# RWKV-7 hybrid step on eight cores: row-half order of the masked products, and a reordered last stage

## The chip, the cores and the metric

The kernel runs on the 8 cores of one Trainium2 chip (two dies of four cores) as one program without traffic between cores. The time is the device time of the slowest core, in microseconds (us); a kernel's time is the median of several executions. One execution is also profiled, and the profile shown is that of its slowest core, core 2. Engines are named as in the profile: PE is TensorE (PEld its weight loads), DVE is VectorE, ACT is ScalarE, POOL is GpSimd, SP is the engine that issues the DMAs. GB/s is what a core's DMA queues moved.

## The reference

One layer of a decoder. With `xn = rmsnorm(x)` and `p = xn @ w_in`, it computes

```
s   = s*decay_t + (s @ -kk_t) outer (kk_t*a_t) + v_t outer k_t      # per head, 12 heads of 64 x 64, token by token
m   = sigmoid(gA) * (groupnorm(s @ r)... @ w_branch_rwkv) + sigmoid(gB) * (pool(u) @ w_branch_pool)
x   = x + rmsnorm(m @ w_out) * g_mix_post
h   = rmsnorm(x) * g_ffn_pre                                         # 1024 wide
x   = x + rmsnorm((silu(h @ W_gate) * (h @ W_up)) @ w_ffn_out) * g_ffn_post      # 2816 wide
```

for a prompt of 2048 tokens and 8 short sequences of 8 tokens, in float32. The outputs are the tokens' `x` and the final states.

## The kernel before

Three phases follow one another on every core. Phase a projects all tokens. Phase b runs the recurrence over the whole prompt on every core, in 16 blocks of 128 tokens, and then one block of 8 sample tokens (17 blocks `t`); only the core's own last two prompt blocks and the sample block also produce outputs ("full" blocks, `full(t)`). Phase c takes the core's own 264 tokens (`TO`) through the branches, `w_out` and the FFN.

Feature-major tiles have 128 partitions, so two heads of 64 lie in one tile: even heads in rows 0 to 63, odd heads in rows 64 to 127 (`q_(h)`).

**A block of phase b.** PE forms for each head the masked products of `be` and `ke` with `ar` (L1135 to L1151) into the banks `pA`, `pA`, `pB`, `pB` of the steps `h % 4`. A plain block does it in 6 steps of 4 matmuls (two heads' worth per step, all four in one row half), a full block in 12 steps of 2 matmuls. Each step raises `ah`; DVE waits for it at L917, copies the product under a mask into `lT` and `m3` (L920/L921, L925/L926) and raises `am`, which PE awaits before it writes that bank again four steps later. Between step 3 and step 4 of a plain block stands `solve` (L1328, 12 matmuls); in a full block `attend` (L1336 to L1338) stands ahead of each of the steps 4 to 9. After each group of four heads DVE adds the identity (`ph`, L932). POOL makes `tt16` for the groups 0 and 1 from it (`first_level`, L685), DVE that of group 2 (L936), and PE transposes groups 0 and 1 (L1174), runs `states` (L1349, L1350) and transposes group 2. Six levels of paired products follow (L1282, L1294, L1300 with DVE L955 between), each waiting for the one before.

**Phase c.** Weights come in 76 slabs of 128 output columns. For each, SP loads `wraw` (`NRAW` = 4 buffers, reloaded after the slab's `wl`), ACT rounds it to `wh` (`hi_w`, L1481) and DVE takes the rest `wl = wraw - wh` (`lo_w`, L1525) into one of `NSPLIT` = 3 buffers; each product is then three matmuls (`split3`, L63 to L65: hi*hi, hi*lo, lo*hi). Slabs 0 to 7 are the branches, each gated by DVE (L1568 to L1574), 8 to 15 `w_out`, 16 to 59 the FFN's first matrix (22 pairs: gate half into `pa`, up half into `pb`), 60 to 75 the second. All engines run in hand-written program order, and `done(i)` semaphores tie them.

A norm is: ACT squares (L1489, L1503), DVE adds the eight into `acc` (L1536), PE sums over partitions (L1621), DVE and POOL form the power (L1542, L1473), DVE a diagonal (L1546), PE spreads it to a row `prow` (L1625). After `w_out` this happens twice in a row with nothing for PE in between:

```
mean_row(0)                 # norm of y
residual(0, gpost)          # y *= gain*row (L1553); x += y (L1557), both on DVE, 8 chunks
...                         # squares of x
mean_row(1)                 # norm of x
for c in range(KB):         # mf = x*gain*row (L1588); ACT hi part (L1506); DVE lo part (L1590)
```

and only then PE starts FFN slab 0, chunk by chunk, as `hl_done` comes.

## Time and profile before

| what | value |
|---|---|
| median of 3 runs | 1692.78 us (1687.45 to 1693.79) |
| profiled execution, its own time | 1690.14 us |
| span of its slowest core, from first to last instruction | 1688.3 us |
| spans of the other cores | 1662.8 to 1687.2 us |
| PE busy over the span | 1449.0 us (86%) |
| DVE, ACT, POOL busy | 1015.8, 667.7, 387.7 us |

The share of busy PE is a mean over stages with different limits, so the stages are read apart: times in the timeline are us from the span's start. Phase c begins at about 1377. In a timeline row the first number is the start, the second how long the merged instructions took, `xN` how many were merged (a float32 matmul leaves two records), and the brackets give the engine's idle time just before and what ended it.

### The profile page before, as it was taken

The page shows a single profiled execution, that of the slowest core. Times are in us where ns is not written, and L with a number is a line of the kernel's source. Part 1 is how long each engine was busy: PE and PEld are TensorE (multiplying, and loading weights), DVE is VectorE, ACT ScalarE, POOL GpSimd, SP SyncE. Part 2 cuts the span into 40 slices and gives each one's busy share as a digit, 9 for nine tenths or more (in the row PEclk, how much of TensorE's full clock was granted, in tenths as well). Part 3 has the DMA queues.
Part 4 walks back from the last instruction along what each step waited for, and adds up shares of the span by engine and source line. Part 5 has one row for each costly group of instructions (what it writes and reads, how often), then busy time and mean ns, then how long its engine had stood idle before and what let it go on. Part 6 is the DMA issues. An engine that isn't in the chain of part 4 may idle for free. (4 is left out here: it accounts for less than half of the span.)

```text
span 1688.3 us, 31516 instructions; the slowest of 8 cores (1662.8 to 1688.3 us)
## 1 busy us (share of the span) xinstructions
PE 1449.0 (86%) x12857; PEld 1326.8 (79%) x12857; DVE 1015.8 (60%) x2006; ACT 667.7 (40%) x1266; POOL 387.7 (23%) x298
## 2 busy tenths in 40 slices
PE   6989999999488889888898888988778738599996
PEld 6989999999477777777777777776667428599996
DVE  5745555793367766777777776776552126655544
ACT  4111101232255555666655555564251103344441
POOL 2000000473123332323333332332422210000000
PEclk8989999999689999999999999999985559799998
DMA  5522122274400000000000000110000136245551
GB/s 171 179 70 73 55 69 72 81 194 116 114 14 21 22 22 22 22 22 2 22 22 22 22 22 22 32 35 3 6 26 2 31 107 230 87 141 184 191 193 55
DMA packets 87917, 117.88 MB, mean 70 GB/s; under 512 B 15392, under 2 KB 71200, under 8 KB 87648
## 3 DMA queue, kind: packets, MB, share of 16 engines
q1 hardware_dynamic: 87776, 115.88, 22.7%
q8 instruction: 104, 1.70, 0.4%
q14 instruction: 37, 0.30, 0.1%
HBM read 95.09 MB, written 20.77 MB: 69 GB/s over the span
## 5 line engine op out<-in xcount | busy, mean ns | idle before, releaser
L63 PE MATMUL a_pp<-a_xh,a_wh 128*128 128x384 f32 (+2 forms) x824 | 265.4, 322 | 13.6 <-DVE a_wl L182 10.6
L64 PE MATMUL a_pp<-a_xl,a_wh 128*128 128x384 f32 (+2 forms) x824 | 263.7, 320 | 0.0
L65 PE MATMUL a_pp<-a_xh,a_wl 128*128 128x384 f32 (+2 forms) x824 | 263.7, 320 | 0.0
L955 DVE TENSOR_TENSOR b_x<-b_pB,b_lvl 128x512 f16<-128x512 f32 (+1 forms) x246 | 157.7, 674 | 72.8 <-PE b_pB L1282 71.3
L63 PEld LDWEIGHTS a_pp<-a_xh,a_wh 128*128 128x128 f32 x824 | 160.6, 195 | 14.6 <-issue 11.3
L64 PEld LDWEIGHTS a_pp<-a_xl,a_wh 128*128 128x128 f32 x824 | 160.6, 195 | 0.0
L65 PEld LDWEIGHTS a_pp<-a_xh,a_wl 128*128 128x128 f32 x824 | 160.2, 194 | 0.0
L1525 DVE TENSOR_TENSOR c_wl<-c_wraw,c_wh 128x1024 fp32r<-128x1024 f32 (+1 forms) x76 | 99.5, 1310 | 87.8 <-ACT c_wh L1481 87.8
L1282 PE MATMUL b_pB<-b_t,b_ph 128*128 128x128 f16 (+1 forms) x984 | 92.2, 218 | 46.9 <-DVE b_x L955 25.3
L1282 PEld LDWEIGHTS b_pB<-b_t,b_ph 128*128 128x128 f16 (+1 forms) x984 | 59.2, 96 | 75.7 <-DVE b_x L955 38.9
L785 ACT ACTIVATE b_t<-b_pA 128x512 f16<-128x512 f32 (+1 forms) x147 | 80.9, 550 | 68.7 <-PE b_pA L1294 65.4
L785 ACT ACTIVATE b_t<-b_pC 128x512 f16<-128x512 f32 (+1 forms) x147 | 85.3, 580 | 57.1 <-PE b_pC L1294 57.1
L1481 ACT ACTIVATE c_wh<-c_wraw 128x1024 fp32r<-128x1024 f32 (+1 forms) x76 | 85.1, 1119 | 33.6 <-DMA c_wraw<-in_w_branch 19.7
L364 DVE SCALAR_TENSOR_TENSOR a_out<-a_dif,a_mu,a_raw 128x384 f32<-128x384 f32 (+2 forms) x85 | 76.1, 895 | 28.0 <-DMA s_fm<-a_out 19.8
L182 POOL TENSOR_TENSOR a_wl<-a_wraw,a_wh 128x1024 fp32r<-128x1024 f32 x29 | 72.4, 2514 | 50.0 <-ACT a_wh L178 50.0
L716 POOL TENSOR_TENSOR b_rn<-b_rn,b_mhalf 128x12 f32<-128x12 f32 (+1 forms) x17 | 38.5, 2267 | 192.1 <-DVE b_rn L994 192.1
L685 POOL TENSOR_TENSOR b_tt<-b_ph,b_w 128x512 f16<-128x512 f16 (+1 forms) x34 | 37.6, 1108 | 146.2 <-DVE b_ph L932 146.2
L1473 POOL TENSOR_TENSOR c_rstd<-c_rstd,c_mhalf 128x3 f32<-128x3 f32 x3 | 2.6, 852 | 294.8 <-DVE c_rstd L1542 294.8
L852 ACT ACTIVATE b_xu<-b_pD 128x768 f32<-128x768 f32 (+1 forms) x34 | 27.5, 810 | 103.6 <-PE b_pD L1328 72.7
L249 POOL TENSOR_TENSOR a_rstd<-a_rstd,a_mhalf 128x3 f32<-128x3 f32 x6 | 5.9, 991 | 271.0 <-DVE a_rstd L321 271.0
L178 ACT ACTIVATE a_wh<-a_wraw 128x1024 fp32r<-128x1024 f32 x38 | 39.4, 1055 | 72.3 <-DMA a_wraw<-in_w_in 63.6
L974 DVE TENSOR_TENSOR b_x<-b_pB,b_ident 128x512 f16<-128x512 f32 (+1 forms) x51 | 33.3, 661 | 57.2 <-PE b_pB L1309 57.1
(274 smaller groups left out, 4138.2 us busy)
## 6 DMA issues: line engine op xcount, KB each, us to landing
c_wraw<-in_w_ffn_in SPq DMA_DIRECT2D x44, 512.0 KB, 3.5
a_wraw<-in_w_in SPq DMA_DIRECT2D x38, 512.0 KB, 4.6
b_fm<-s_fm SPq DMA_DIRECT2D x14, 832.0 KB, 5.7
c_wraw<-in_w_ffn_out SPq DMA_DIRECT2D x16, 704.0 KB, 4.6
s_fm<-a_out SPq DMA_DIRECT2D x52, 192.0 KB, 1.9
a_xraw<-in_xT SPq DMA_DIRECT2D x16, 384.0 KB, 5.8
s_fm<-a_out SPq DMA_DIRECT2D x33, 128.0 KB, 1.7
c_wraw<-in_w_branch SPq DMA_DIRECT2D x8, 512.0 KB, 10.6
```

Source lines behind the costliest of these rows:

```text
L63: pe.matmul(out, lhs[0], rhs[0], start=first, stop=False)
L64: pe.matmul(out, lhs[0], rhs[1], start=False, stop=False)
L65: return pe.matmul(out, lhs[1], rhs[0], start=False, stop=last)
L178: act.activation(slot(i)[0], wraw[:, i % NWRAW], ACT.Copy).then_inc(wh_done, 1)
L182: eng.tensor_tensor(slot(i)[1], wraw[:, i % NWRAW], slot(i)[0].bitcast(F32), ALU.subtract).then_inc(sem, 1)
L364: dve.scalar_tensor_tensor(out[:, b, 0:w], dif[:, 0:w], mu[:, s:s + 1], raw[:, b, 1:1 + w], ALU.mult, ALU.add).then_inc(mixed_done, 1)
L716: pool.tensor_tensor(rn[0:n, 1], rn[0:n, 0], mhalf[0:n], ALU.pow).then_inc(S["rn"], 1)
L785: act.activation(dst, src, ACT.Copy).then_inc(S["tc"], 1)
L955: dve.tensor_tensor(x16[0:n, hs, 0:n], bank(pB, g % 2, n), lb, ALU.mult).then_inc(S["xm"], 1)
L1282: mm = pe.matmul(o[0:n, 0:n], ph[0:n, k, 0:n], t16[0:n, k, 0:n], start=True, stop=True)
L1481: act.activation(wh[:, i % NSPLIT, 0:width(i)], wraw[:, i % NRAW, 0:width(i)], ACT.Copy).then_inc(wh_done, 1)
L1525: dve.tensor_tensor(wl[:, i % NSPLIT, 0:width(i)], wraw[:, i % NRAW, 0:width(i)], wh[:, i % NSPLIT, 0:width(i)].bitcast(F32), ALU.subtract ...
```

## The change

Three edits.

1. **Phase b.** The loop over masked products goes by pairs of heads, `h0` and `h0 + 1`: each matmul of the even head (rows 0 to 63) is followed by the same matmul of the odd head (rows 64 to 127). The waits of the pair stand ahead of it: for `am` of step `h0 - 3` (before: `h - 4` for each step), and the four heads of `attend` ahead of a pair rather than two ahead of each step.
2. **Phase c, weights.** `NSPLIT` is 5 instead of 3; in the gated stage ACT splits slab `c + 5` before `mT`'s hi part rather than after, DVE takes its `wl` before `mT`'s lo part rather than after; in the FFN both splits also stand ahead.
3. **Phase c, norms.** POOL adds the residual `x += y`. The FFN gets `h` without its norm: `hT` is the split of `x * gffn` (ACT L1529 and DVE L1584 of the changed kernel), so it starts while the squares of `x` are still summed (ACT `sq8`, two folding adds on DVE). PE sums them behind FFN slab 1 and spreads the row behind slab 2; DVE keeps the row in `row1` and multiplies both halves of each FFN pair by it (`zf`, `mf`), two DVE instructions more per pair. `hT` lies in `o`, `sq8` in `gate`. ACT runs one small Silu ahead of the stage.

```
-                    for h in range(steps(t)):
-                        if h == (2 if full(t) else 1):
+                    for h0 in range(0, steps(t), 2):
+                        if h0 == (2 if full(t) else 0):
                             pe.wait_ge(S["kets"], done(t))
...
-                            attend(u2, range(2 * h - 8, 2 * h - 6), n2)
-                        if h >= 4:
-                            pe.wait_ge(S["am"], done(step0(t) + h - 4))
+                            attend(u2, range(2 * h0 - 8, 2 * h0 - 4), n2)
+                        if h0 >= 4:
+                            pe.wait_ge(S["am"], done(step0(t) + h0 - 3))
...
                             for w, keys in enumerate((be, ke)):
                                 for i in range(2):
-                                    b = h // 2 * 2 + i
-                                    mm = pe.matmul(p[:, (2 * w + i) * P:(2 * w + i + 1) * P], keys[q_(h), b], ar[q_(h), u, b, 0], start=True, stop=True)
-                        mm.then_inc(S["ah"], 1)
+                                    b = h0 // 2 * 2 + i
+                                    for h, p in pair_of_heads:
+                                        mm = pe.matmul(p[:, (2 * w + i) * P:(2 * w + i + 1) * P], keys[q_(h), b], ar[q_(h), u, b, 0], start=True, stop=True)
+                                        if w == i == 1:
+                                            mm.then_inc(S["ah"], 1)
...
-NRAW, NSPLIT = 4, 3
+NRAW, NSPLIT = 4, 5
...
+            def add_residual(r):                                  # POOL
+                for c in range(KB):
+                    pool.wait_ge(yn_done, done(KB * r + c))
+                    pool.tensor_tensor(x[:, c], x[:, c], y[:, c], ALU.add).then_inc(x1_done, 1)
...
             for c in range(KB):                                   # ACT
                 act.wait_ge(x1_done, done(c))
-                act.wait_ge(acc_done, done(KB + c - 2))
-                act.activation(sq[:, c % 2], x[:, c], ACT.Square).then_inc(sq_done, 1)
-            for c in range(KB):
-                act.wait_ge(hf_done, done(c))
-                act.activation(hT[:, c, 0], mf[:, c % 2], ACT.Copy).then_inc(hh_done, 1)
+                act.activation(hT[:, c, 0], x[:, c], ACT.Copy, scale=gffn[:, c:c + 1]).then_inc(hh_done, 1)
+                act.activation(sq8[:, c], x[:, c], ACT.Square).then_inc(xsq_done, 1)
...
+            def lo_h(c):                                          # DVE
+                dve.wait_ge(hh_done, done(c))
+                dve.scalar_tensor_tensor(hT[:, c, 1], x[:, c], gffn[:, c:c + 1], hT[:, c, 0].bitcast(F32), ALU.mult, ALU.subtract).then_inc(hl_done, 1)
...
             for f in range(FB):                                   # DVE
+                dve.wait_ge(slab_done, done(FFN0 + 2 * f))
+                dve.wait_ge(silu_done, done(f - 2))
+                dve.tensor_tensor(zf[:, f % 2], pa[:, f % 2, 0:TO], row1[:], ALU.mult).then_inc(z_done, 1)
                 lo_w(FFN0 + 2 * f + NSPLIT)
                 dve.wait_ge(slab_done, done(FFN0 + 2 * f + 1))
+                dve.tensor_tensor(mf[:, f % 2], pb[:, f % 2, 0:TO], row1[:], ALU.mult).then_inc(zu_done, 1)
...
                     product(acc_[:, f % 2, 0:TO], i, hT, range(KB), True, True, hl_done if f == half == 0 else None).then_inc(slab_done, 1)
+                    if (f, half) == (0, 1):
+                        sums(1)
+                    if (f, half) == (1, 0):
+                        spread(1)
```

PE in a plain block of phase b, from the transposes of `be` to the transposes of `tt`, before:

```order
L1095 MATMUL b_pC<-b_ident,b_be 128x128 x6
L1150 MATMUL b_pA<-b_ar,b_be 128x128 x2
L1150 MATMUL b_pA<-b_ar,b_ke 128x128 x2
L1150 MATMUL b_pA<-b_ar,b_be 128x128 x2
L1150 MATMUL b_pA<-b_ar,b_ke 128x128 x2
L1150 MATMUL b_pB<-b_ar,b_be 128x128 x2
L1150 MATMUL b_pB<-b_ar,b_ke 128x128 x2
L1150 MATMUL b_pB<-b_ar,b_be 128x128 x2
L1150 MATMUL b_pB<-b_ar,b_ke 128x128 x2
L1328 MATMUL b_pD<-b_xu,b_tt 128x64 x12
L1150 MATMUL b_pA<-b_ar,b_be 128x128 x2
L1150 MATMUL b_pA<-b_ar,b_ke 128x128 x2
```

and the same place in the changed kernel:

```order
L1095 MATMUL b_pC<-b_ident,b_be 128x128 x6
L1154 MATMUL b_pA<-b_ar,b_be 128x128 x4
L1154 MATMUL b_pA<-b_ar,b_ke 128x128 x4
L1154 MATMUL b_pB<-b_ar,b_be 128x128 x4
L1154 MATMUL b_pB<-b_ar,b_ke 128x128 x4
L1333 MATMUL b_pD<-b_xu,b_tt 128x64 x12
L1154 MATMUL b_pA<-b_ar,b_be 128x128 x4
L1154 MATMUL b_pA<-b_ar,b_ke 128x128 x4
L1179 MATMUL b_pB<-b_ident,b_tt 128x128 x8
```

The matmuls are as many as before; within a row of four they now alternate between the row halves, and nothing else moved past them.

DVE at the start of phase c, from the first splits to the second branch slab, before:

```order
L1525 TENSOR_TENSOR c_wl<-c_wraw,c_wh 128x1024 x3
L1568 TENSOR_TENSOR c_mf<-c_gate,c_pa 128x264
L1569 TENSOR_TENSOR c_bf<-c_gate,c_pb 128x264
L1572 TENSOR_TENSOR c_mf<-c_mf,c_bf 128x264
L1574 TENSOR_TENSOR c_mT<-c_mf,c_mT 128x264
L1525 TENSOR_TENSOR c_wl<-c_wraw,c_wh 128x1024
```

and in the changed kernel:

```order
L1549 TENSOR_TENSOR c_wl<-c_wraw,c_wh 128x1024 x5
L1602 TENSOR_TENSOR c_mf<-c_gate,c_pa 128x264
L1603 TENSOR_TENSOR c_bf<-c_gate,c_pb 128x264
L1606 TENSOR_TENSOR c_mf<-c_mf,c_bf 128x264
L1549 TENSOR_TENSOR c_wl<-c_wraw,c_wh 128x1024
L1609 TENSOR_TENSOR c_mT<-c_mf,c_mT 128x264
```

Five splits instead of three now stand ahead of the first gated product, and each later split ahead of the lo part of `mT`.

DVE between `w_out` and the FFN, from the second norm chunk to the first instruction of the FFN, in the changed kernel (before, each of the eight chunks had L1553, L1536 and L1557 on DVE, then a second norm, then L1588 and L1590):

```order
L1584 SCALAR_TENSOR_TENSOR c_o<-c_x,c_gffn,c_o 128x264
L1579 SCALAR_TENSOR_TENSOR c_y<-c_y,c_gpost,c_prow 128x264
L1584 SCALAR_TENSOR_TENSOR c_o<-c_x,c_gffn,c_o 128x264 x3
L1590 TENSOR_TENSOR c_gate<-c_gate 128x1056
L1590 TENSOR_TENSOR c_gate<-c_gate 128x528
L1566 TENSOR_SCALAR c_rstd<-c_pst 128x1 x2
L1566 TENSOR_SCALAR c_rstd<-c_pst 8x1
L1570 TENSOR_SCALAR c_diag<-c_ident,c_rstd 128x128 x2
L1570 TENSOR_SCALAR c_diag<-c_ident,c_rstd 8x8
L1574 COPY c_row<-c_prow 128x264
L1625 TENSOR_TENSOR c_zf<-c_pa,c_row 128x264
```

The norm of `x` (L1566 to L1574) now stands behind `hT` (L1584, written into `o`) instead of ahead of it.

## Rows read from the trace of the kernel before

**Rows 1.** Windows: busy us (instructions) of PE, PEld, DVE, ACT, POOL; PEclk, DMA share, GB/s

```profile
1448.50:1484.00 35.50, 16.69 (x64) 13.70 (x65) 19.39 (x55) 11.00 (x22) 1.71 (x2) 0.57 0.10 30
1484.00:1668.20 184.20, 184.20 (x1511) 184.20 (x1511) 97.68 (x108) 81.31 (x113) 0.00 (x0) 1.00 0.52 169
```

**Rows 2.** Timeline of PE in one plain block of phase b

```profile
758.99 2.89 PE L1328 MATMUL b_pD<-b_xu,b_tt 128*128 128x64 f32 x24
761.82 0.71 PE L1150 MATMUL b_pA<-b_ar,b_be 64*128 64x128 f32 x4
...
763.46 0.62 PE L1174 MATMUL b_pB<-b_ident,b_tt 128*128 128x128 f16 x8
...
766.65 0.39 PE L1174 MATMUL b_pC<-b_ident,b_tt 128*128 128x128 f16 x4
```

**Rows 3.** Timeline of PE's weight loads there: first loads of steps 0 and 1

```profile
756.25 0.52 PEld L1150 LDWEIGHTS b_pA<-b_ar,b_be 64*128 64x128 f32 x4 [0.17 <-issue]
...
756.80 0.29 PEld L1150 LDWEIGHTS b_pA<-b_ar,b_be 64*128 64x128 f32 x2
```

**Rows 4.** Timeline of DVE and POOL in the same block

```profile
757.45 0.44 DVE L925 COPY_PREDICATED b_lT<-b_mask,b_pA 128x256 f32<-128x256 uint32 x1 [3.43 <-issue]
...
761.91 1.17 POOL L685 TENSOR_TENSOR b_tt<-b_ph,b_w 128x512 f16<-128x512 f16 x1 [0.96 <-DVE b_ph L932]
...
763.03 2.28 POOL L721 TENSOR_TENSOR b_pl<-b_lT,b_ph 128x512 f16<-128x512 f32 x2
763.11 0.44 DVE L925 COPY_PREDICATED b_lT<-b_mask,b_pA 128x256 f32<-128x256 uint32 x1 [1.28 <-PE b_pA L1150]
...
764.60 1.25 DVE L932 TENSOR_TENSOR b_ph<-b_lT,b_ident 128x512 f16<-128x512 f32 x1
```

**Rows 5.** Timeline of a full block (t = 15): PE's masked products

```profile
1204.35 0.70 PE L1144 MATMUL b_pB<-b_ar,b_be 64*128 64x256 f32 x2
...
1206.66 0.70 PE L1144 MATMUL b_pB<-b_ar,b_be 64*128 64x256 f32 x2
...
1211.29 0.48 PE L1144 MATMUL b_pA<-b_ar,b_be 64*128 64x256 f32 x1
1211.31 0.48 PE L1144 MATMUL b_pB<-b_ar,b_be 64*128 64x256 f32 x1
```

**Rows 6.** Gated stage of phase c: timeline of DVE and PE

```profile
1396.34 0.42 DVE L1568 TENSOR_TENSOR c_mf<-c_gate,c_pa 128x264 f32<-128x264 f32 x1
...
1401.67 0.36 PE L63 MATMUL c_pa<-c_o,c_wh 128*128 128x264 f32 x1 [0.40 <-DVE c_mf L1572]
...
1425.80 0.47 PE L63 MATMUL c_py<-c_mT,c_wh 128*128 128x264 f32 x1 [2.87 <-DVE c_mT L1574]
```

**Rows 7.** The page's group of DVE's weight splits (count, busy us, mean ns)

```profile
L1525 DVE TENSOR_TENSOR c_wl<-c_wraw,c_wh 128x1024 fp32r<-128x1024 f32 (+1 forms) x76 | 99.5, 1310 | 87.8 <-ACT c_wh L1481 87.8
```

**Rows 8.** The fifth weight slab: SP's issue, then its DMA (us to landing last)

```profile
1388.78 1.04 SPq L1438 DMA_DIRECT2D c_wraw<-in_w_branch  x1
...
c_wraw<-in_w_branch SPq DMA_DIRECT2D x1, 512.0 KB, 11.0
```

**Rows 9.** From `w_out` to the FFN: timeline of DVE and PE

```profile
1455.07 0.49 DVE L1553 SCALAR_TENSOR_TENSOR c_y<-c_y,c_gpost,c_prow 128x264 f32<-128x264 f32 x1 [1.83 <-PE c_prow L1625]
...
1470.67 0.56 PE L63 MATMUL c_pa<-c_hT,c_wh 128*128 128x264 f32 x1 [1.59 <-DVE c_hT L1590]
...
1480.67 0.42 PE L63 MATMUL c_pb<-c_hT,c_wh 128*128 128x264 f32 x1
```

**Rows 10.** POOL's float32 adds by form (busy us, mean ns)

```profile
L674 POOL TENSOR_TENSOR b_on<-b_on,b_xu 128x768 f32<-128x768 f32 x2 | 3.6, 1802 | 0.2
...
L742 POOL TENSOR_TENSOR b_pc<-b_pc,b_uf 128x128 f32<-128x128 f32 x4 | 1.6, 432 | 0.2
```

**Rows 11.** Tail of the kernel: DVE's first and last residual instructions

```profile
1678.44 0.49 DVE L1553 SCALAR_TENSOR_TENSOR c_y<-c_y,c_gffnpost,c_prow 128x264 f32<-128x264 f32 x1 [1.84 <-PE c_prow L1625]
...
1685.03 0.43 DVE L1557 TENSOR_TENSOR c_x<-c_x,c_y 128x264 f32<-128x264 f32 x1
```

More of the change, by code:

```diff
@@ L1393, in phase_c @@
         mf, bf = m.sb("mf", [P, 2, TO]), m.sb("bf", [P, 2, TO])
-        mT, hT = m.sb("mT", [P, KB, 2, TO], F32R), m.sb("hT", [P, KB, 2, TO], F32R)
+        mT = m.sb("mT", [P, KB, 2, TO], F32R)
+        hT = o
+        sq8 = gate
+        zf = m.sb("zf", [P, 2, TO])
         y = m.sb("y", [P, KB, TO])
@@ L1531, in add_square @@
                 if c == 0:
[L1532 removed]
+                    dve.wait_ge(ss_done, done(2 * (n // KB) - 1))
                     dve.tensor_copy(acc[:], sq[:, 0]).then_inc(acc_done, 1)
@@ L1616, in product, with sums, spread @@
                 return mm
-            def row(r):
-                pe.wait_ge(acc_done, done(KB * (r + 1) - 1))
-                for a, (t, w) in enumerate(tiles):
-                    mm = pe.matmul(pst[0:w, a:a + 1], acc[:, t:t + w], ones[:], start=True, stop=True)
+            def sums(r):
+                if r == 1:
+                    pe.wait_ge(fold_done, done(1))
+                    for a, (t, w) in enumerate(tiles):
+                        for k in range(2):
+                            mm = pe.matmul(pst[0:w, a:a + 1], sq8[:, k, t:t + w], ones[:], start=k == 0, stop=k == 1)
+                else:
+                    pe.wait_ge(acc_done, done(KB * (r // 2 + 1) - 1))
+                    for a, (t, w) in enumerate(tiles):
+                        mm = pe.matmul(pst[0:w, a:a + 1], acc[:, t:t + w], ones[:], start=True, stop=True)
                 mm.then_inc(ss_done, 1)
+            def spread(r):
                 pe.wait_ge(diag_done, done(r))
@@ L1639, in _ @@
                 product(py[:, c % 2, 0:TO], i, mT, range(KB), True, True, ml_done if c == 0 else None).then_inc(slab_done, 1)
-            row(0)
-            row(1)
+            sums(0)
+            spread(0)
             for f in range(FB):
@@ L1651, in _ @@
                     pe.wait_ge(wl_done, done(i))
-                    pe.wait_ge(sq_done, done(2 * KB + c - 2))
+                    pe.wait_ge(sq_done, done(KB + c - 2))
                     product(py[:, c % 2, 0:TO], i, gT, range(half * KH, half * KH + KH), half == 0, half == 1,
                             gl_done if c == 0 else None).then_inc(slab_done, 1)
-            row(2)
+            sums(2)
+            spread(2)
     return m.sems, m.held
```

87 lines of the change are left out of this document (52 added, 35 removed).

## Prediction

> **What bounds the kernel now.** I read the stage windows first, then the timelines of the places that the change touches, engine by engine, then PE's waits there. No engine bounds the whole: three regimes follow one another. In the FFN PE is busy all of 184.20 us at the full granted clock of 1.00 [rows 1], while DVE has 97.68 us of work; only fewer or faster matmuls would shorten it. Ahead of it lies a hole: in 35.50 us between the last `w_out` slab and 1484 PE works 16.69 us, at a mean clock of 0.57 [rows 1]. Two norms stand there in series, each a chain over five engines. And phase b is a chain inside each block, in which PE hands to DVE or POOL and waits for them; there an instruction counts only if the next link waits for it.
>
> **Masked products, plain blocks.** The rows show what the two row halves do now. Four weight loads take 0.52 us, so with 0.19 us for the last they follow each other at 0.11 us; a step has eight. Yet step 1, in the other half, starts 0.55 us after step 0, that is five loads later and not eight [rows 3]. So a step already overlaps its neighbour by three loads in eight. Steps 0 to 3 take from 756.25 to 758.99, 2.74 us [rows 2, 3]; with perfect alternation each pair would take eight slots of 0.11 us, so 16 slots and a start, 1.9 us. Steps 4 and 5 take 763.46 - 761.82 = 1.64 us [rows 2]; alternated, about 1.0. PE's saving is 0.84 + 0.64 = 1.5 us in a block.
>
> Not all of it reaches the end. Behind the steps PE transposes groups 0 and 1 of `tt`, and group 1 comes from POOL at 761.91 + 1.17 = 763.08 [rows 4]. This chain starts with DVE's first masked copy at 757.45 and never waits for PE up to step 3, so it stays: the even head of the first pair is complete after its eighth slot in either order. PE can thus be early by only 763.46 - 763.1 - latency = 0.3 to 0.5 us. The other link, DVE's copies of steps 4 and 5, waits 1.28 us for PE at 763.11 [rows 4]; PE comes 1.5 us earlier there less the pair's own second half, so DVE starts 0.9 us earlier, its `tt16` of group 2 too, and the transposes at 766.65 are then held by `states`, 0.5 us earlier. I take 0.5 us for each of the 13 plain blocks that have a `solve` (the first has none and I count nothing): 6.5 us. Bounds: nothing, if PE's time was all slack, and all of PE's 1.5 us, 19.5 us.
>
> **Full blocks.** In t = 15 a step with its two heads of `attend` takes 1206.66 - 1204.35 = 2.31 us, and DVE waits for each. Two neighbouring steps with nothing between start 0.02 us apart [rows 5], so they already run together. The edit brings the steps 4 to 9 together too. The `be` and `ke` halves of a step take about 1.1 us (0.70 us for one half's records, the other's behind it), so three pairs save 3 us of PE. But DVE forms the mean of the outputs behind its copies of both heads of the last such pair, which now come at once, and the second of them (a 0.7 us pair of copies) takes back about that: I take 2.3 us. In t = 14 DVE's copies bound the stage (twelve heads without `attend`): nothing. The sample block's products are short: 0.5. Together phase b gives 6.5 + 2.3 + 0.5 = 9.3 us. The new waits cost nothing there: `kets` in plain blocks is awaited ahead of step 0 instead of step 1, and PE's first load shows only 0.17 us of idle [rows 3], with that copy long made; `am` of step 1 is done before `solve` ends. If that cover went, the whole block would move by the wait.
>
> **Gated stage.** Before, DVE's loop has four instructions of 0.42 us and a split of 1.23 to 1.31 [rows 6, 7], 2.9 to 3.0 us of work, but with two waits for ACT it takes longer: from the first gate at 1396.34 to the last `mT` chunk, for which PE starts at 1425.80, lie seven periods and some 2.3 us of an eighth, so 3.9 us a slab, and PE waits, as at 1401.67 [rows 6]. The edit fills the first wait with the split, so a slab would take 2.9 us: over seven slabs 7 us. But five splits must stand ahead of the first gated product instead of three. The fifth slab's load is issued at 1388.78 and lands 11.0 us later, at 1399.8 [rows 8]; ACT's and DVE's split follow (1.2 us on DVE [rows 7], somewhat less on ACT), so the first gate runs at 1402.1 instead of 1396.34 [rows 6], 5.8 us late. Then 1402.1 + 8 x 2.95 = 1425.7 against 1425.8 now, when PE gets the last chunk of `mT` [rows 6]. The gain is paid back by the start: I take 0, with bounds of -4 (the start late and PE's clock down after its idle time) and +3 (the load lands sooner).
>
> **The hole ahead of the FFN.** DVE's first scaled `y` ends at 1455.56 [rows 9]. POOL's add of 264 columns: between 432 ns for 128 and 1802 ns for 768 [rows 10] the line gives 0.72 us. Then ACT's hi part and DVE's lo part (0.4 each, like DVE's other instructions of 264 columns [rows 9, 11]): with latencies PE starts FFN slab 0 at 1457.4 instead of 1470.67 [rows 9]. The pace of a chunk is then that of POOL and DVE. Do they run side by side? POOL runs L721 from 763.03 for 2.28 us, and DVE's L932, with two inputs in SBUF, is started in it at 764.60 and takes 1.25 us, ending 0.54 us behind POOL's end at 765.31 [rows 4]: it seems to have stood still meanwhile. So POOL's add and DVE's lo part, which also reads two SBUF tiles, follow one another: 0.72 + 0.43 = 1.15 us a chunk; side by side it would be 0.75. PE has 0.7 us of work in it at half clock: at full clock 1511 records take 184.20 us [rows 1], 0.122 us each, so a slab of 24 takes 2.93 us, and a chunk of three 0.37, at half clock twice that. Slab 0 is done at 1457.4 + 7 x 1.15 + 0.7 = 1466 (1463 side by side), against 1480.67 [rows 9]. Slab 1: before, it began at 1480.67 [rows 9], and the clock was up at 1484 [rows 1], 3.3 us after the gaps ended; I let slab 1 run 4 us, to 1470. Then slabs 2 and 3, 5.9, and the doubled sums and the spread row, for which I allow 2.3 (half a dozen passes of 0.11 to 0.2 each, twice for the sums): 1478.1. DVE's chain behind the row (copy 0.4, `zf` 0.4, split 1.2, `mf` 0.4, gate 0.5, latencies) takes 3.1 us, so PE waits 0.2 to 0.4 us more: slab 4 starts at 1478.4. Before, slab 1 passes 3.3 of its 5.9 us at half clock and the rest in half the time, and with slabs 2 and 3 that ends at 1480.67 + 3.3 + 1.3 + 5.9 = 1491. The gain is 12.5 us held up by the lock, 15.7 side by side; I take 13.4, nearer the row. In the bounds 11 and 17.
>
> The Trainium skill says this of the pair (SBUF — State Buffer, on the port pair shared by DVE and GpSimd): it is an exclusive lock, and a DVE instruction with two SBUF inputs and a GpSimd instruction that reads SBUF block each other fully. By it alone the gain would be 12.5 us, and without it 15.7. The rows above agree with it, once.
>
> **The FFN.** Two more DVE instructions a pair, 0.84 us, on top of 97.68 us in 184 [rows 1]: DVE has some 4.4 us of work in a pair, PE 5.86, and a pair's result is wanted one pair later. Cost 0; with the cover gone, 0.84 x 22 = 18 us. The Silu's table load moves ahead, off the path either way.
>
> **The tail.** DVE's eight pairs run from 1678.44 to 1685.46, 0.88 us each [rows 11]. With the adds on POOL the scaled `y` needs no second SBUF input, so POOL's 0.72 sets the pace, plus waits: gain 0.4, bounds -1 and +1.
>
> **Sum.** 9.3 + 0 + 13.4 + 0.4 = 23.1 us, from the profiled execution's own 1690.1 to 1667.0. That execution lies 2.6 us under the median of the runs, so the median goes from 1692.8 to 1669.7; I say 1669.5.
>
> **Rivals.**
> - *Alternation brings nothing to the end.* The halves overlap already and POOL's chain holds the block. For it: the 0.4 us that is left under POOL. Against: DVE's 1.28 us wait for PE. Only phase c's 13.8 stays: 1679.
> - *All of PE's 1.5 us comes out.* Then 19.5 + 2.3 + 0.5 + 13.8 = 36.1: 1656.5. Against it stands POOL's finish at 763.08.
> - *The late start of the gates isn't made up.* The five splits cost their 5.8 us, and PE, idle for 5 us, works at half clock for a slab or two. Then the gated stage loses 4 to 6: 1675.
> - *Slower: alternating halves don't overlap.* If each matmul waited for the one in the other half (one takes 0.27 us by itself), the 48 records of a block would take 13.1 us instead of 4.4, and 13 blocks 113 us more: 1780. It decides from 13.8 / 13 = 1.1 us a block. Against it stand the starts 0.02 us apart in the two halves [rows 5].
> - *The FFN gives it back.* DVE's cover fails, 18 us: 1688, no change.
>
> **How the numbers follow.** Forecast 0.62, nothing from alternation 0.13, all of it 0.05, late gates 0.10, serial halves 0.05, FFN 0.05. What this measurement can tell from no change is about 0.5%, 8.5 us: 1684.3 to 1701.2. Below lie the forecast, the first three rivals: 0.90; within 0.05; above 0.05. The forecast's own terms (0 to 10 in the plain blocks, -4 to +3, 11 to 17) give 1661 to 1678; to hold 8 in 10 the range takes in the first and third rival and stops short of the second: 1658 to 1681.
>
> **What would show it.** Steps 0 to 3 in under 2.1 us and group 1's transposes right behind POOL's L685; the block period shorter by 0.5 us; the first gate near 1402 minus what phase b gave, and PE's wait for the last `mT` chunk unchanged in time; FFN slab 0 about 2 us behind the first scaled `y`, at 1.15 us a chunk with POOL and DVE taking turns. I'm wrong if the period falls by 1 us or more or not at all, if the gated stage is shorter as a whole, or if PE waits in the FFN beyond slab 4.

## The result, and the profile after

The changed kernel takes 1665.68 us (median of 4 runs, 1662.79 to 1674.79), the kernel before 1693.06 on the same chip: a ratio of 0.9855 with a 95% interval of 0.9811 to 0.9898, so 24.5 us less, where 23.1 were forecast. The forecast for the median was 1669.5. Measured again beside the experiments the ratio was 0.9859 (0.9837 to 0.9880). The ratios leave out executions in which one die ran in a slower state, with a lower granted clock. The page of the profiled execution (own time 1665.24 us):

```profile
span 1663.4 us, 31567 instructions; the slowest of 8 cores (1652.5 to 1663.4 us)
PE 1415.1 (85%) x12863; PEld 1291.8 (78%) x12863; DVE 1026.9 (62%) x2021; ACT 672.0 (40%) x1267; POOL 404.4 (24%) x314
```

DVE and POOL have more work than before, PE 34 us less, part of it because its records last longer at half clock and there is less of that. To see where the time went I measured the same stretches on all eight cores of both executions and took the median, since cores differ by 25 us among themselves:

| stretch (us, median of 8 cores) | before | after | gain | forecast |
|---|---|---|---|---|
| phase b, first to last `solve` record | 814.8 | 807.3 | 7.5 | 9.3 |
| phase c's first weight load to the first scaled `y` | 74.9 | 78.9 | -4.0 | 0 |
| first scaled `y` to the down projection | 152.6 | 139.0 | 13.6 | 13.4 |
| tail | 9.9 | 9.4 | 0.5 | 0.4 |

The four gains add up to 17.6 us, while the median of the eight spans fell by 22.3 (1680.1 to 1657.9) and the slowest core's by 24.9. Of what is left, 2.4 us lie ahead of the first `solve`, in phase a, which the change does not touch, and the first block; the rest is that medians of stretches need not add up, and that the cores lie closer together after the change (1652.5 to 1663.4) than before (1662.8 to 1688.3). The core shown from here on is core 2, the one that [rows 1 to 11] are from; after the change it is the fastest of the eight.

**A plain block.** Timeline of PE, DVE and POOL, the block that answers to [rows 2, 3, 4]:

```profile
745.95 0.72 PE L1154 MATMUL b_pA<-b_ar,b_be 64*128 64x128 f32 x8
...
747.94 2.89 PE L1333 MATMUL b_pD<-b_xu,b_tt 128*128 128x64 f32 x24
750.76 0.71 PE L1154 MATMUL b_pA<-b_ar,b_be 64*128 64x128 f32 x8
...
752.83 0.40 PE L1179 MATMUL b_pB<-b_ident,b_tt 128*128 128x128 f16 x4 [0.58 <-POOL b_tt L685]
...
755.58 0.39 PE L1355 MATMUL b_pD<-b_vt,b_ket 128*128 128x128 f32 x2
756.07 0.40 PE L1179 MATMUL b_pC<-b_ident,b_tt 128*128 128x128 f16 x4
```

```profile
752.05 0.44 DVE L925 COPY_PREDICATED b_lT<-b_mask,b_pA 128x256 f32<-128x256 uint32 x1
...
753.53 0.92 DVE L932 TENSOR_TENSOR b_ph<-b_lT,b_ident 128x512 f16<-128x512 f32 x1
754.49 1.53 DVE L936 TENSOR_TENSOR b_tt<-b_ph,b_w 128x512 f16<-128x512 f16 x1
```

```profile
751.62 1.16 POOL L685 TENSOR_TENSOR b_tt<-b_ph,b_w 128x512 f16<-128x512 f16 x1 [0.95 <-DVE b_ph L932]
752.74 4.29 POOL L721 TENSOR_TENSOR b_pl<-b_lT,b_ph 128x512 f16<-128x512 f32 x3
```

Steps 0 to 3 take 747.94 - 745.95 = 1.99 us instead of 2.74. But the third transposes, 10.40 us behind the first load before, now come at 10.12: 0.28 us sooner, no more, and the block's period goes from 47.27 to 46.98. They start right behind DVE's L936, which ends at 756.02 and took 1.53 us where it had taken 0.69; POOL's three low parts (L721) run under it. In the kernel before, DVE and PE stood there like this:

```profile
765.88 0.69 DVE L936 TENSOR_TENSOR b_tt<-b_ph,b_w 128x512 f16<-128x512 f16 x1
766.42 0.39 PE L1350 MATMUL b_pD<-b_vt,b_ket 128*128 128x128 f32 x2
```

There the transposes (766.65) follow the last state product by 0.23 us, about the distance between any two of these products, so PE did not wait; L936 had ended 0.08 us before. In the changed kernel they follow it by 756.07 - 755.58 = 0.49 us.

**The gated stage.** Timeline of DVE (phase c's first weight load is issued at 1359.39), to be read beside [rows 6]:

```profile
1381.62 1.23 DVE L1549 TENSOR_TENSOR c_wl<-c_wraw,c_wh 128x1024 fp32r<-128x1024 f32 x1 [2.05 <-ACT c_wh L1506]
1382.76 0.42 DVE L1602 TENSOR_TENSOR c_mf<-c_gate,c_pa 128x264 f32<-128x264 f32 x1
...
1386.84 1.23 DVE L1549 TENSOR_TENSOR c_wl<-c_wraw,c_wh 128x1024 fp32r<-128x1024 f32 x1 [2.78 <-ACT c_wh L1506]
...
1388.33 0.42 DVE L1602 TENSOR_TENSOR c_mf<-c_gate,c_pa 128x264 f32<-128x264 f32 x1
...
1391.35 0.42 DVE L1602 TENSOR_TENSOR c_mf<-c_gate,c_pa 128x264 f32<-128x264 f32 x1
```

The first gate waits for the fifth split, as forecast, and then the second gate waits once more, for the sixth slab (2.78 us of idle); it comes 4.5 to 6.6 us behind the first in three cores and 2.9 to 3.3 in the others. From there a slab takes 2.7 us here and 2.9 in most cores instead of 3.88. PE's clock fell too, as this window of core 2 shows:

```profile
1379.09:1389.33 10.24, 5.12 (x23) 5.15 (x24) 5.20 (x10) 2.98 (x4) 0.00 (x0) 0.50 0.96 324
```

All eight cores have such a stretch of 10.2 us (13.7 in one), beginning 20 to 23 us after phase c's first load; in the kernel before only one core has one within 30 us of that load, of 3.4 us. It makes four cores wait once more at the third gate, for PE's product of slab 2, which takes 4.6 to 5.4 us instead of 2.93: 0.24 to 1.42 us of idle DVE. Over the eight cores the first gate comes 26.2 us after the first load (17.8 before), the end of the last `mT` chunk 51.1 (47.2 before).

**The hole.** Timelines of DVE, POOL and PE, in place of [rows 9]:

```profile
1435.50 1.29 DVE L1579 SCALAR_TENSOR_TENSOR c_y<-c_y,c_gpost,c_prow 128x264 f32<-128x264 f32 x3 [1.84 <-PE c_prow L1670]
1437.52 1.04 DVE L1584 SCALAR_TENSOR_TENSOR c_o<-c_x,c_gffn,c_o 128x264 fp32r<-128x264 f32 x1 [0.73 <-ACT c_o L1529]
...
1440.20 0.48 DVE L1579 SCALAR_TENSOR_TENSOR c_y<-c_y,c_gpost,c_prow 128x264 f32<-128x264 f32 x1
1440.60 0.57 DVE L1584 SCALAR_TENSOR_TENSOR c_o<-c_x,c_gffn,c_o 128x264 fp32r<-128x264 f32 x1
1441.10 0.48 DVE L1579 SCALAR_TENSOR_TENSOR c_y<-c_y,c_gpost,c_prow 128x264 f32<-128x264 f32 x1
```

```profile
1436.14 2.14 POOL L1491 TENSOR_TENSOR c_x<-c_x,c_y 128x264 f32<-128x264 f32 x3 [3.12 <-DVE c_y L1579]
1439.05 4.53 POOL L1491 TENSOR_TENSOR c_x<-c_x,c_y 128x264 f32<-128x264 f32 x5 [0.77 <-DVE c_y L1579]
...
1643.70 5.62 POOL L1491 TENSOR_TENSOR c_x<-c_x,c_y 128x264 f32<-128x264 f32 x8 [2.80 <-DVE c_y L1579]
```

```profile
1438.71 0.56 PE L63 MATMUL c_pa<-c_o,c_wh 128*128 128x264 f32 x1 [3.25 <-DVE c_o L1584]
...
1445.19 0.28 PE L63 MATMUL c_pb<-c_o,c_wh 128*128 128x264 f32 x1
...
1448.13 1.12 PE L1660 MATMUL c_pst<-c_ones,c_gate 128*128 128x1 f32 x12
...
1452.22 0.92 PE L1670 MATMUL c_prow<-c_diag,c_ones_row 128*128 128x128 f32 x6
...
1456.24 0.36 PE L63 MATMUL c_pa<-c_o,c_wh 128*128 128x264 f32 x1
```

Slab 0 starts 3.2 us behind the first scaled `y` (15.6 before), slab 1 9.7 us behind it, slab 4 20.7; before, slab 4 stood at 35.9. A chunk takes 0.90 us, in which DVE has no gap (0.40 for the scaled `y`, 0.50 for the lo part) and neither has POOL, whose adds, 0.70 us apart in the tail, are 0.90 apart here. In core 1, whose clock was at 1.2 GHz until 1457 and not only until 1444, slab 4 comes 22.2 us behind.

### The profile page after: what moved, and what is told of

It reads as the page before. It is cut to its first block and busy times, and to the rows that moved or that the text cites. A ratio compares the mean times of both kernels' runs of the same rounds, so it can differ in the third digit from the quotient of the medians.

```text
span 1663.4 us, 31567 instructions; the slowest of 8 cores (1652.5 to 1663.4 us)
## 1 busy us (share of the span) xinstructions
PE 1415.1 (85%) x12863; PEld 1291.8 (78%) x12863; DVE 1026.9 (62%) x2021; ACT 672.0 (40%) x1267; POOL 404.4 (24%) x314
## 5 line engine op out<-in xcount | busy, mean ns | idle before, releaser
L63 PE MATMUL a_pp<-a_xh,a_wh 128*128 128x384 f32 (+2 forms) x824 | 264.3, 321 | 16.8 <-DVE a_wl L182 12.6
L364 DVE SCALAR_TENSOR_TENSOR a_out<-a_dif,a_mu,a_raw 128x384 f32<-128x384 f32 (+2 forms) x85 | 72.0, 846 | 36.1 <-DMA s_fm<-a_out 28.0
L63 PE MATMUL c_pa<-c_o,c_wh 128*128 128x264 f32 x224 | 67.9, 303 | 29.2 <-DMA c_o<-s_o 17.8
L685 POOL TENSOR_TENSOR b_tt<-b_ph,b_w 128x512 f16<-128x512 f16 (+1 forms) x34 | 37.6, 1107 | 147.0 <-DVE b_ph L932 147.0
L63 PEld LDWEIGHTS c_pa<-c_o,c_wh 128*128 128x128 f32 x224 | 44.5, 199 | 30.7 <-issue 29.7
## 6 DMA issues: line engine op xcount, KB each, us to landing
c_wraw<-in_w_branch SPq DMA_DIRECT2D x8, 512.0 KB, 12.5
```

The source lines that it names most:

```text
L63: pe.matmul(out, lhs[0], rhs[0], start=first, stop=False)
L364: dve.scalar_tensor_tensor(out[:, b, 0:w], dif[:, 0:w], mu[:, s:s + 1], raw[:, b, 1:1 + w], ALU.mult, ALU.add).then_inc(mixed_done, 1)
```

## The experiments

Every ratio is to the kernel before, run on the same chip.

**1. The new order of the masked products alone.** Phase b as changed, phase c as before; the diff is the first part of the one shown above.

> The kernel before with the new order of the masked products alone. What the profile of the changed kernel suggests: a plain block takes 46.98 us instead of 47.27, and the blocks from t = 14 to the sample block some 4 us less, so phase b gives 7 to 8 us and the kernel comes to about 1685.5. The prediction's own term was 9.3 us: 1684, with plain blocks of 46.8. Rival, the clock: shorter waits move TensorE's half-clock stretches into plain blocks of the slowest core, at 1.6 to 3.3 us each, and little is left: 1690, with blocks of 48.6 or 50.3 us among those of 46.98. The last stage should show what it shows before: last chunk of the merged product some 47 us after the stage's first weight load, 15.6 us from the first scaled y to FFN slab 0.

Measured: 0.9941 (0.9919 to 0.9962), 10.0 us less. Blocks of 46.98 us; phase b 804.0 us in the median. So the forecast's 9.3 was the better number for the whole kernel, though not for its parts: of 3.4 us in twelve plain periods it had made 6.5. The rest comes from the end of phase b. The windows of t = 15 and of the sample block, before and after (length, busy us of PE, PEld, DVE, ACT, POOL, then PEclk, DMA share, GB/s):

```profile
1194.56:1281.60 87.04, 67.55 (x564) 55.95 (x562) 41.47 (x99) 26.18 (x63) 29.57 (x37) 0.80 0.07 15
1281.60:1338.30 56.70, 40.29 (x345) 31.08 (x345) 14.72 (x71) 6.16 (x21) 14.32 (x24) 0.60 0.08 23
```

```profile
1185.86:1270.19 84.33, 64.48 (x563) 53.54 (x562) 41.00 (x99) 26.15 (x63) 29.57 (x37) 0.78 0.07 15
1270.19:1320.60 50.41, 33.70 (x346) 25.26 (x347) 14.52 (x71) 6.17 (x21) 14.32 (x24) 0.67 0.09 26
```

t = 15 falls from 87.0 to 84.3, and from 84.0 to 81.0 in the cores with the least clock loss: 3 us, for three pairs that each take 3.44 us with their four heads instead of twice 2.31 [rows 5]. The sample block takes 50.4 to 51.0 us wherever the clock does not drop far, but 56.7 to 57.7 in 8 of the 16 cores of the kernel before and experiment 2 (here at 0.60), and in no core of experiment 1 or of the changed kernel's first profile. The other profiles bear this out, though not without exception: with the old order of the full blocks 9 cores of 24 (experiment 5 has 1 of 8), with the new one 3 of 88, at 55.6 us, one of them in the changed kernel's second profile. I did not expect that gain, and why the clock holds better there stays open.

The last stage, which is the old one here, did not show quite what it showed before: its last `mT` chunk comes 48.7 us after the first load (47.2 before, 47.7 in experiment 5, which has the old stage too), and the first scaled `y` at 78.6 us (74.9 and 75.9). From the first gate to the last chunk go 29.4 us in all three; what differs is when the third slab lets the first gate start (19.3 here, 17.8 before, 18.3 in experiment 5) and PE's clock behind the last chunk. The -4.0 of the table above is therefore the most that can be read from it: the changed kernel's 78.9 is 4.0 us later than before, but 0.3 later than here and 3.0 later than in experiment 5. That the five splits make the gates late is surer: the first gate comes at 25.4 to 27.1 us in every kernel with five ahead.

**2. The last stage alone.** The reverse: the old loop of the masked products, everything else changed.

> The changed kernel with the masked products in their old order. If the stages only add up, as the profiles suggest: FFN slab 1 and what follows 13.6 us sooner behind the first scaled y, the tail 0.5 us shorter, and the last chunk of the merged product 3.8 us later than before (51.0 against 47.2 us after the stage's first weight load): 10.3 us less than before, 1682.5. If the late gates cost nothing by themselves and that delay came from something in phase b, such as the clock at its end, the last chunk comes at 47 to 48 us and the kernel takes 1679. Plain blocks take 47.27 us in either case.

Measured: 0.9923 (0.9897 to 0.9949), 13.0 us less; plain blocks 47.27; first scaled `y` to the down projection 139 us; the last `mT` chunk 50.1 us after the first load. The two halves add up: 10.0 + 13.0 against 24.5 and 23.9 for both. The late chunk is the last stage's own doing.

**3. Three slabs ahead of the first gate.** `NSPLIT` stays 5; DVE's part is shown, ACT's `hi_w` changes alike. `catch_up(c)` in the `w_out` stage is one slab, and two at c = 1 and 3:

```
+AHEAD = 3
...
-            for i in range(NSPLIT):
+            for i in range(AHEAD):
                 lo_w(i)
...
-                lo_w(c + NSPLIT)
+                lo_w(c + AHEAD)
...
                 add_square(c, c)
-                lo_w(OUT0 + c + NSPLIT)
+                for i in catch_up(c):
+                    lo_w(i)
```

> The changed kernel, but three weight slabs instead of five are split ahead of the first gated product; the other two are caught up in the w_out stage, where DVE has 1.65 us of work in 2.93. Theory that the fifth slab's landing makes the gates late: first gate about 18 us after the stage's first weight load instead of 26.2, then the pace of DVE's own work, 2.9 us, so the last chunk of the merged product at 41 to 43 us instead of 51.0, and the kernel 8 us under the changed one: 1657.5. Rival, the weight transfers bound the stage: the slabs land when they land (the seventh some 29 to 31 us after the first load), the gates start at 18 us but go at 3.5 to 3.9 us a slab, the last chunk comes at 46 to 48 us, and the gain is 3 us or less: 1663 to 1665. If catching up in the w_out stage costs PE something, it shows as more than 27.8 us from the last chunk to the first scaled y.

Measured: 0.9808 (0.9785 to 0.9832), some 8 us under the changed kernel. First gate 20.2 us after the first load, last `mT` chunk at 44.5, first scaled `y` at 72.6 instead of 78.9. Between the theories: the gates start earlier by 6.0 us rather than 8, and some slabs are waited for, as in core 3:

```profile
1398.61 0.43 DVE L1613 TENSOR_TENSOR c_mf<-c_mf,c_bf 128x264 f32<-128x264 f32 x1
1399.81 1.23 DVE L1556 TENSOR_TENSOR c_wl<-c_wraw,c_wh 128x1024 fp32r<-128x1024 f32 x1 [0.76 <-ACT c_wh L1512]
```

So five splits ahead cost 6 us. The change's other edit there, the split inside the wait for ACT, brings the last chunk to 44.5 us from 47.2 to 48.7 in the three kernels with the old stage: from the first gate to the last chunk go 25.1 us instead of 29.4, and the later first gate (20.2) takes part of it back.

**4. POOL's low parts late.**

```
                     for g in range(3):
+                        if g == 1:
+                            pool.wait_ge(S["t2u"], done(t))
                         low_part(t, g, n)
```

> The changed kernel, but POOL computes the low parts of head groups 1 and 2 (L721) only when DVE's first level of group 2 (L936) is done; only the order of POOL against DVE changes. Theory that DVE stands still under POOL's low parts: L936 takes 0.69 us again instead of 1.53, PE's third transposes are held by the state products alone and come 0.3 to 0.4 us sooner, plain blocks take 46.6 us instead of 46.98, and the kernel comes to about 1661.5. Rival, the block is held elsewhere (by ACT's or DVE's copies behind the transposes, or by the state products): 46.98 stays, 1665.5. Rival, the later low parts are wanted: blocks of 47.2 us or more, 1669 or more.

Measured: 0.9809 (0.9785 to 0.9832); plain blocks 46.70 us. The block in core 2, DVE and then PE:

```profile
757.74 0.69 DVE L938 TENSOR_TENSOR b_tt<-b_ph,b_w 128x512 f16<-128x512 f16 x1
```

```profile
758.84 0.39 PE L1357 MATMUL b_pD<-b_vt,b_ket 128*128 128x128 f32 x2
759.07 0.39 PE L1181 MATMUL b_pC<-b_ident,b_tt 128*128 128x128 f16 x4
```

DVE's first level of group 2 is back at 0.69 us, and the transposes follow the state products without a gap, 9.85 us behind the block's first load (at 749.22) instead of 10.12. The theory holds: alternation is worth 0.57 us a block (47.27 to 46.70), and the collision took half of it. In time it gives some 8 us where I expected 4 (the intervals of the two ratios, 0.9785 to 0.9832 and 0.9837 to 0.9880, leave 1 to 16). Phase b takes 801.0 us in the median, 6.3 less than the changed kernel's; thirteen periods account for 3.6 of them, and the rest is clock or within the intervals.

**5. The same wait in the kernel before.**

> The kernel before with POOL's low parts of groups 1 and 2 behind DVE's first level of group 2, and nothing else. In its plain block DVE's sum of group 2 (L932) takes 1.25 us under POOL and L936 0.69, and PE's third transposes start right behind the state products. If, as I read it, the state products hold that block, L932 falls to 0.9 or less and the period stays 47.27 within 0.05: 1692, no change. If DVE held it there too, as it does in the changed kernel (46.98 to 46.70 with this edit), the period falls by 0.3 and the kernel by 3.5 us: 1689.

Measured: 0.9979 (0.9964 to 0.9994), plain blocks 47.26 to 47.27: L932 falls from 1.25 to 0.69 us and nothing moves, so there the state products did hold the block. The 3.5 us come from elsewhere, about 1.1 of them in t = 14 (57.0 instead of 58.1 us); some may be the sample block's clock, which fell in one core of this profile and in three of the kernel before. I had said no change; the time is the one that I gave to the rival, 1689, and the rival's mechanism, shorter plain blocks, did not occur.

**6. Only steps 4 and 5 alternate.** In plain blocks steps 0 to 3 keep their old order.

```
+                            turns_ = [pair_of_heads] if h0 == 4 else [[hp] for hp in pair_of_heads]
+                            for heads_ in turns_:
                                 for w, keys in enumerate((be, ke)):
                                     for i in range(2):
                                         b = h0 // 2 * 2 + i
-                                    for h, p in pair_of_heads:
+                                        for h, p in heads_:
```

> The changed kernel, but in plain blocks only steps 4 and 5 alternate between the halves; steps 0 to 3 run in their old order, so PE spends 0.75 us more there. If POOL's chain (its first level of group 1, then three low parts under which DVE's L936 stands still until the third ends) sets when the third transposes start, steps 0 to 3 are worth nothing and the plain block stays at 46.98 us, the kernel at 1666 to 1669. If PE's own time in those steps counts, the block takes 47.2 us or more, halfway back or further, and the kernel some 3 us more.

Measured: 0.9892 (0.9832 to 0.9952), plain blocks 47.26: the theory that steps 0 to 3 are worth nothing fell. Core 0, DVE:

```profile
760.63 0.45 DVE L925 COPY_PREDICATED b_lT<-b_mask,b_pA 128x256 f32<-128x256 uint32 x1
...
762.11 1.26 DVE L932 TENSOR_TENSOR b_ph<-b_lT,b_ident 128x512 f16<-128x512 f32 x1
763.41 0.69 DVE L936 TENSOR_TENSOR b_tt<-b_ph,b_w 128x512 f16<-128x512 f16 x1
```

and PE:

```profile
759.34 0.71 PE L1156 MATMUL b_pA<-b_ar,b_be 64*128 64x128 f32 x8
...
764.16 0.40 PE L1181 MATMUL b_pC<-b_ident,b_tt 128*128 128x128 f16 x4 [0.38 <-DVE b_tt L936]
```

The copy of step 4 starts 1.29 us behind the pair's first product, and so it did before (763.11 - 761.82, [rows 2, 4]): when two steps run in turn, the even one is complete only with the odd one. For DVE, which takes step 4 first, that pair's alternation gives nothing. What brings DVE forward is that steps 0 to 3 end 0.75 us sooner. Before, DVE's L936 ended (766.57) 0.08 us ahead of the transposes that PE began without a wait, and to shorten the block both had to come sooner.

**7. The residual adds ahead of the FFN on DVE.** The tail's stay on POOL.

```
-            add_residual(0)                    # POOL
...
                 scaled_y(c, gpost)             # DVE
+                dve.wait_ge(yn_done, done(c))
+                dve.tensor_tensor(x[:, c], x[:, c], y[:, c], ALU.add).then_inc(x1_done, 1)
```

> The changed kernel with the residual adds ahead of the FFN on DVE instead of POOL; the tail's stay on POOL. What the changed kernel shows is 0.90 us a chunk, DVE busy all of it (0.40 for the scaled y and 0.50 for the lo part), POOL's add 0.94 instead of 0.74 alone. If DVE's own work sets that pace, the add's 0.34 comes on top: 1.24 us a chunk, less what the two slow each other down, 1.15 to 1.2; from the first scaled y to slab 1 then go 11 to 12 us instead of 10.0, and the kernel takes 1.5 us more, 1667. Rival, the prediction's theory that POOL's add and DVE's lo part shut each other out: then moving the add to DVE costs nothing at all or gains, 9.5 to 10 us to slab 1, 1665.

Measured: 0.9854 (0.9832 to 0.9876), not to be told from the changed kernel; the stretch to slab 1 is 11.6 us instead of 10.0. Core 5, DVE:

```profile
1454.59 0.48 DVE L1577 SCALAR_TENSOR_TENSOR c_y<-c_y,c_gpost,c_prow 128x264 f32<-128x264 f32 x1
1455.11 0.43 DVE L1616 TENSOR_TENSOR c_x<-c_x,c_y 128x264 f32<-128x264 f32 x1
1455.46 0.48 DVE L1582 SCALAR_TENSOR_TENSOR c_o<-c_x,c_gffn,c_o 128x264 fp32r<-128x264 f32 x1
1455.87 0.48 DVE L1577 SCALAR_TENSOR_TENSOR c_y<-c_y,c_gpost,c_prow 128x264 f32<-128x264 f32 x1
```

1.27 us a chunk, 0.37 more than with POOL beside it; the lo part takes 0.48 without POOL's add and 0.57 with it. POOL's help is real, 1.6 us, and small.

**8. The norm row ahead of the FFN again.**

```
             spread(0)
+            sums(1)
+            spread(1)
             for f in range(FB):
...
-                    if (f, half) == (0, 1):
-                        sums(1)
-                    if (f, half) == (1, 0):
-                        spread(1)
```

> The changed kernel with the second norm's row ahead of FFN slab 0 instead of behind slabs 1 and 2; the chain per chunk, the splits and the FFN's own edits stay. PE then has no FFN work until DVE's two folded adds (2.0 us), PE's sums (1.1), DVE's and POOL's power (1.2), the diagonal and PE's row are done: from the first scaled y to slab 0 some 15 us instead of 3.2, and slab 1 at 15 + 2.9 to 5 us instead of 10.0. From the first scaled y to the down projection, 139.0 us in the changed kernel, it should take 146 if the clock stays up and 149 if it drops again to half as before the change; the kernel 1673 to 1676. Rival: the row costs little by itself, since sums and row also take PE 2 us inside the FFN, and the gain came from the chain per chunk: 142 us, 1669.

Measured: 0.9904 (0.9870 to 0.9937), 1676.8 us. Core 0, DVE's first scaled `y` and PE's two passes:

```profile
1443.34 1.29 DVE L1579 SCALAR_TENSOR_TENSOR c_y<-c_y,c_gpost,c_prow 128x264 f32<-128x264 f32 x3 [1.84 <-PE c_prow L1670]
```

```profile
1454.43 2.04 PE L1660 MATMUL c_pst<-c_ones,c_gate 128*128 128x1 f32 x12 [11.13 <-DVE c_gate L1590]
1458.49 1.74 PE L1670 MATMUL c_prow<-c_diag,c_ones_row 128*128 128x128 f32 x6 [2.03 <-DVE c_diag L1570]
```

PE is idle for 11.13 us, then works at 1.2 GHz (the passes take 2.04 and 1.74 us instead of the 1.12 and 0.92 above), and slab 0 starts 16.8 us behind the scaled `y`. The stretch to the down projection is 147.5 us against 139.0: the row behind the slabs is worth 8.5 us of the hole's 13.6, and the rest of the edit, mainly the shorter chain of a chunk, the other 5.

**9. Both places mended** (experiments 3 and 4 together).

> The changed kernel with both mended places together: three slabs split ahead of the first gate, and POOL's low parts of groups 1 and 2 behind DVE's first level of group 2. If the two causes are separate places of one chain, the gains add: plain blocks 46.70 us, last chunk of the merged product 44 to 45 us after the stage's first load, some 3.5 + 5.5 = 9 us under the changed kernel, 1657. Rival: an earlier last stage runs into other cores' transfers and part is given back: 1660 to 1663, with the last chunk at 47 us or more.

Measured: 0.9786 (0.9761 to 0.9811), 1655.4 us. Blocks of 46.70, last `mT` chunk at 44.8, scaled `y` at 72.4. The interval lies below that of the changed kernel beside it (0.9837 to 0.9880). Against that kernel it is some 12 us less, where experiments 3 and 4 found some 8 each and 9 were expected; the stages account for 10, 6.4 us up to the scaled `y` and 13 periods of 0.28.

**10. State products between the transposes,** where PE waits 0.58 us for POOL's L685. On top of 9:

```
-                        if two and g == (2 if full(t) else 1):
+                        if two and g == (2 if full(t) else 0):
                             states(q, u2, n2)
```

> The kernel with both mended places (three slabs ahead, low parts late), and in plain blocks the state products stand between the transposes of group 0 and 1 instead of behind group 1, where PE now waits 0.58 us for POOL's L685. If that wait is the block's next holder, plain blocks take 46.2 us instead of 46.70, and the kernel comes to 1650, 6 us less than with both. Rival, ACT's copy of group 1's transposes, now late, holds the first doubling: 46.6 us or more, 1654 to 1656.

Measured: 0.9775 (0.9739 to 0.9810). Blocks of 46.14 us, the 0.56 us that PE's wait had held. In time the step from 9 to 10 is not resolved: 6 us were expected and 2 found, in a wide interval. In core 0, the slowest of the profile, the clock fell in eight blocks of twelve, which then took 47.8 to 49.6 us. The mean over the cores is 4 us less than in experiment 9 (1643.2 against 1647.1 in the median execution), so part of the gain is lost in the slowest core.

**11. Two slabs ahead.** On top of 10:

```
-AHEAD = 3
+AHEAD = 2
```

A third slab is caught up in the `w_out` stage, at c = 5.

> As the run before with the state products between, but only two weight slabs are split ahead of the first gate. If the gates' start still counts, the first gate comes 3 to 5 us sooner than with three ahead (16 instead of 20 us after the stage's first load) and the last chunk of the merged product 2 us sooner (42.5 instead of 44.7): 1648. If the weight slabs' landing bounds the stage now, the gates start sooner and go slower, and the last chunk still comes at 44 to 45 us: no gain, 1650.

Measured: 0.9766 (0.9725 to 0.9807). First gate 19.5 us after the first load instead of 20.3, last chunk 44.6 as in 10. That is the time of the second theory, but not its mechanism. Core 0, DVE's first and third gate:

```profile
1376.36 0.43 DVE L1611 TENSOR_TENSOR c_mf<-c_gate,c_pa 128x264 f32<-128x264 f32 x1 [5.84 <-DMA c_gffnpost<-in_gffnpostT]
...
1384.31 0.43 DVE L1611 TENSOR_TENSOR c_mf<-c_gate,c_pa 128x264 f32<-128x264 f32 x1 [2.48 <-issue]
```

In seven of the eight cores the first gate waits 1.3 to 5.8 us for the constants, whose loads stand behind the third slab's; the gates use none of them. The third gate waits for PE, 1.8 to 2.8 us in five cores: the profile names no releaser, but the gate comes 0.3 us behind the end of PE's slab 2. That slab is split only behind the first gate, and PE then does it in part at 1.2 GHz. From there the pace is 2.92 us, that of PE's slabs. This or version 10 is the fastest seen; the two are not resolved: 38 to 40 us under the kernel before.

The twelfth kernel was the changed one again:

> The changed kernel itself, for a comparison on the same chip with the others of this call: 1664 to 1667, and the stages as in its first profile (plain blocks 46.98 us; first gate 20.5 to 28 us after the last stage's first weight load; last chunk of the merged product 48 to 52 us after it).

Measured: 1669.7 us, above the 1664 to 1667 expected; first gate 26.5 us and last `mT` chunk 50.8 us after the first load.

## Why the prediction was right, step by step

The time, the sign and the range held; several terms did not, and their errors nearly cancelled. That 24.5 us came out next to 23.1 is in part luck: the four stretches that the terms were made for gained 17.6 in the profiles.

- **Plain blocks: mis-sized.** Predicted 0.5 us in each of 13 blocks, 6.5; measured 0.28 in twelve, and the period into t = 14 grew by 0.3 to 0.5. "DVE starts 0.9 us earlier" is near (0.76). The step that failed is "the transposes at 766.65 are then held by `states`": DVE's L936 held them, slowed from 0.69 to 1.53 us under POOL's low parts. The profile before had the sign: L932 took 1.25 us there for the same reason. I used that row for the hole and not for the block it stood in. Experiments 4 and 5 show the cause; without the collision the block gives 0.57, near the 0.5 forecast.
- **Full block: 2.3 forecast, 3 measured,** since a pair saves 1.19 us (2 x 2.31 - 3.44) and DVE takes back less than I allowed. The clock's part in the sample block was not foreseen. With it the 9.3 for phase b came out at 7.5 in the profile of the changed kernel and 10.8 in that of experiment 1 (814.8 to 804.0).
- **Gated stage: the mechanism right, the sum wrong.** The late start (5.8 forecast, 8.4 measured) comes from the fifth split, and the pace of 2.95 us is there too. The step that failed is the landing of the fifth slab. I took it from the kernel before and costed one landing. It lands 24.0 us after the first load (20.8 before, 22.7 and 21.5 in experiments 1 and 5), and slabs 5 and 6 land late too, so that the second gate waits again in three cores. The loss of 4.0 us is the bound I gave, and the reason I gave for it, PE's clock after its idle time, is only a small part: the clock is at half for 10 us in every core, and that shows as the 0.24 to 1.42 us at the third gate of four cores.
- **The hole: 13.4 forecast, 13.6 measured, through two errors.** Slab 0 starts at 3.2 us, not 2.3: DVE, done with three scaled `y`, waits 0.73 us for ACT's first hi part, and its first lo part then takes 1.04 us instead of 0.48, beside POOL's adds. And a chunk takes 0.90, not 1.15. In the medians slab 0 takes 6.8 us instead of the 8.7 of the sum, slabs 1 to 3 with the norm's passes 11.9 instead of 12.3; with these three the 12.5 of the sum for taking turns becomes 13.9, of which 0.3 are lost behind slab 4. The 13.4 was a choice between two sums and not a sum. The other of them, side by side, comes to 15.4 rather than the 15.7 given, since slab 0 holds seven chunk periods, of 0.4 us each.
- **The lock.** The rows agree that each slows the other, POOL's add from 0.70 to 0.90 us and L936 from 0.69 to 1.53, but not that one shuts the other out for the whole instruction: the add and the lo part, 0.70 and 0.40 us start to start without the other, would then take 1.10 us a chunk, and 0.90 is measured. Turns for the columns' part alone are not excluded. An estimate from the rows: POOL's adds grow by 2.14 ns a column [rows 10], DVE's subtractions by 1.05 (0.43 us at 264 columns, 1.23 at 1024), 0.56 and 0.28 us for 264 columns, 0.84 together, which fits into 0.90. The Trainium skill (SBUF — State Buffer, section "SBUF: two separate sides") calls the port pair shared by DVE and GpSimd an exclusive lock, held for the whole instruction. The measured 0.90 us disagree with that for whole instructions, and leave it open for a part of them.
- **FFN and tail** as forecast: 0 (slab 4 waits some 0.2 us, and beyond it PE waits in none of the eight cores), and 0.5 for 0.4.
- **The rivals.** Serial halves and an FFN that gives it back are excluded by the rows. "Late gates not made up" did happen, in a total that other terms saved. "Alternation brings nothing" is excluded by experiment 1, whose interval ends at 0.9962.

## What to carry to other kernels

When an edit makes one engine early, follow the next engine's instruction to its end and look for what the third engine runs under it; a duration that is longer than its twins (1.25 us among 0.69) marks such a place already before the change, where it may still cost nothing, as experiment 5 shows. More work ahead of a loop is paid for by the slowest load it now waits for: put ahead only what the first pass needs, and catch up where the engine has slack. A term that comes out right by two errors is not a checked term: only the stretch by stage shows it.
